# Another order of work at block 1 and at the last tile, without eight unused matmuls

**Trace summary.** One profiled execution on the slowest core, in us unless ns is written; L12 is line 12 of the kernel. 1 busy time (PEld: TensorE's weight loads), 2 busy tenths in 40 slices (PEclk: granted clock), 3 DMA queues, 4 the chain that ended last, 5 costly groups with the idle time before them and its releaser, 6 DMA issues.

```text
span 438.4 us, 7415 instructions; the slowest of 8 cores (435.3 to 438.4 us)
## 1 busy us (share of the span) xinstructions
PE 404.5 (92%) x2434; PEld 220.1 (50%) x2448; DVE 235.4 (54%) x410; ACT 182.2 (42%) x323; POOL 108.3 (25%) x147
## 2 busy tenths in 40 slices
PE   0269799999999999999999999999999999999993
PEld 0234555445555565555555555554545555444441
DVE  0242664567799576942322323223227567788884
ACT  0617645887634333334222222221212222577765
POOL 1400550067400754020222122151112232300000
PEclk9987999999999999999999999999999999999997
DMA  7999997739995230085060000069910221396343
GB/s 163 213 285 340 239 161 120 187 52 146 159 168 88 40 59 2 0 108 85 2 102 1 1 1 0 1 82 159 213 76 1 84 109 54 86 322 272 161 166 154
DMA packets 28319, 51.15 MB, mean 117 GB/s; under 512 B 1551, under 2 KB 18439, under 8 KB 28265
## 3 DMA queue, kind: packets, MB, share of 16 engines
q0 software_dynamic: 17744, 18.88, 30.5%
q1 hardware_dynamic: 10393, 31.53, 22.0%
q10 hardware_dynamic: 144, 0.26, 0.2%
HBM read 60.71 MB, written 9.28 MB: 160 GB/s over the span
## 4 chain that ended last, share of the span: by engine, by line
PE 89%; DMA 6%; ACT 2%; issue 1%; DVE 1%; POOL 0%; ACTq 0%; DVEq 0%; POOLq 0%
PE pbk L377 45%; PE pbk L564 11%; PE pbk L453 7%; PE pbk L541 6%; PE pbk L536 6%; DMA w_scale<-w_ada 6%; PE pbk L475 6%; PE pbk L411 1%; PE pbk L511 1%; PE pbk L548 1%; PE pbk L556 1%; PE pbk L523 1%; PE pbk L464 1%; PE pbk L431 1%; ACT xlo L706 0%
## 5 line engine op out<-in xcount | busy, mean ns | idle before, releaser
L1026 POOL TENSOR_TENSOR mergedT<-sma,smb 128x412 bf16<-128x412 bf16 (+1 forms) x40 | 41.9, 1047 | 141.9 <-DVE smb L905 141.9
L902 DVE TENSOR_TENSOR sma<-pbk,sma 128x412 bf16<-128x412 f32 (+1 forms) x40 | 23.5, 588 | 98.1 <-PE pbk L536 97.3
L377 PE MATMUL pbk<-hT,w_ma 128*128 128x412 bf16 (+1 forms) x320 | 62.4, 338 | 0.0
L377 PE MATMUL pbk<-hT,w_mb 128*128 128x412 bf16 (+1 forms) x320 | 62.4, 337 | 0.0
L665 ACT ACTIVATE sma<-pbk 128x412 bf16<-128x412 f32 (+1 forms) x40 | 20.6, 514 | 95.7 <-PE pbk L377 95.5
L564 PE MATMUL pbk<-w_out,mergedT 128*128 128x512 bf16 x250 | 54.9, 379 | 0.3
L377 PEld LDWEIGHTS pbk<-hT,w_ma 128*128 128x128 bf16 x320 | 31.0, 97 | 25.2 <-issue 0.9
L377 PEld LDWEIGHTS pbk<-hT,w_mb 128*128 128x128 bf16 x320 | 31.2, 98 | 24.7
L564 PEld LDWEIGHTS pbk<-w_out,mergedT 128*128 128x128 bf16 x256 | 25.0, 98 | 30.1
L453 PE MATMUL pbk<-hT,w_a 128*128 128x512 bf16 (+1 forms) x156 | 31.5, 355 | 3.9 <-DVE hT L800 1.9
L541 PE MATMUL pbk<-ug,w_bab 128*128 128x412 bf16 (+1 forms) x160 | 34.5, 337 | 0.0
(11 more groups left out here) (155 smaller groups left out, 536.7 us busy)
## 6 DMA issues: line engine op xcount, KB each, us to landing
xin<-xp SPq DMA_DIRECT2D x8, 512.0 KB, 16.6
xhi<-xp SPq DMA_DIRECT2D x8, 512.0 KB, 19.3
w_f<-w_out SPq DMA_DIRECT2D x2, 2048.0 KB, 10.3
xlo<-xp SPq DMA_DIRECT2D x8, 512.0 KB, 9.7
yp<-xhi SPq DMA_DIRECT2D x8, 512.0 KB, 5.3
yp<-xlo SPq DMA_DIRECT2D x7, 512.0 KB, 2.6
w_scale<-w_ada POOLq DMA_DIRECT2D x2, 1024.0 KB, 21.9
wa_f<-w_in SPq DMA_DIRECT2D x2, 1024.0 KB, 25.5
```

Of the source, the lines that this page charges most:

```text
L377: ins = e.matmul(bk[:, 0:c1 - c0], w[:, k, j * 128:(j + 1) * 128], hT[:, k, c0:c1], start=k == 0, stop=k == 7)
L902: e.tensor_tensor(sma[n % 3][:, 0:w], bk[:, 0:w], sma[n % 3][:, 0:w], ALU.mult).then_inc(s("t1"), up("t1", (i, p)))
L1026: e.tensor_tensor(mergedT[:, i, c0:c1], sma[n][:, 0:c1 - c0], smb[n][:, 0:c1 - c0], ALU.add).then_inc(s("merged"), up("merged", (i, p)))
```

**Timings so far.**

| what | value |
|---|---|
| time, median of 3 (range) | 440.01 us (439.41 to 440.19) |
| the profiled execution | 439.93 us |
| span of its slowest core (all cores 435.3 to 438.4) | 438.4 us |
| TensorE matmul busy | 404.5 us (92%) |
| VectorE busy | 235.4 us (54%) |
| ScalarE busy | 182.2 us (42%) |
| GpSimd busy | 108.3 us (25%) |
| TensorE's share of the chain that ended last | 89% |
| mean granted TensorE clock of that core | 0.986 |

**Task.**

```python
def layer(x, c, prefix, pos0, ...):
    mod = jax.nn.silu(c) @ w_ada + b_ada
    shift, scale, gate = jnp.split(mod, 3, axis=-1)
    h = rmsnorm(x, norm_gain) * (1.0 + scale[:, None]) + shift[:, None]
    z = h @ w_in
    a, ga, u, v, gb, ma, mb = jnp.split(z, cuts, axis=-1)      # 4 x 512 | v, gb 512 | 2 x 1024
    ya, new_pool = pool_mixer(a, prefix, pos0, ...)            # trailing means of a, 128x128 map per group
    ya = ya * jax.nn.silu(ga)
    yb, new_v = spatial_gate(u, v, ...)                        # layernorm of gelu(v), triangular 128x128 maps
    yb = yb * jax.nn.silu(gb)
    merged = jax.nn.sigmoid(ma) * (ya @ w_branch_a) + jax.nn.sigmoid(mb) * (yb @ w_branch_b)
    return x + gate[:, None] * (merged @ w_out), new_pool, new_v

y = rmsnorm(layer(x, ...), final_gain)
```

**Modification.** At block 1 the eight `warm` matmuls are gone, the transposes of the second pair stand ahead of the last of the first half's matmuls, and ScalarE takes the copies of `a` at block 1 ahead of the mean squares of tiles 12 to 15. The last tile of the output takes the order of the others: its left half stands ahead of the finish of the tile before it. The output's stores all count on one semaphore in place of 17.

```diff
@@ -274,11 +274,10 @@
     order += [("X", 4), ("X", 5)] + pair(4) + [("a", 0, 0, 1), ("a", 1, 0, 1), ("X", 6), ("a", 2, 0, 1), ("a", 3, 0, 1), ("X", 7)]
-    order += [("warm", 8, 1), ("T", 1, 0), ("E", 1, 0)] + pair(6) + [("W", "shift0"), ("W", "shift1"), ("W", "v")]
-    order += [("a", g, 1, 0) for g in range(4)] + [("T", 1, 1), ("E", 1, 1)]
-    order += [("X", 8), ("X", 9)] + pair(8) + [("X", 10), ("X", 11)] + pair(10)
-    order += [("a", 0, 1, 1), ("X", 12), ("X", 13)] + pair(12) + [("a", 1, 1, 1), ("X", 14), ("X", 15)]
-    order += [("a", 2, 1, 1), ("T", 2), ("E", 2), ("a", 3, 1, 1)]
+    order += [("T", 1, 0), ("E", 1, 0)] + pair(6) + [("W", "shift0"), ("W", "shift1"), ("W", "v")]
+    order += [("a", g, 1, 0) for g in range(3)] + [("T", 1, 1), ("E", 1, 1), ("a", 3, 1, 0)]
+    order += [("X", 8), ("X", 9)] + pair(8) + [("X", 10), ("X", 11)] + pair(10) + [("a", 0, 1, 1), ("a", 1, 1, 1)]
+    order += [("X", 12), ("a", 2, 1, 1), ("T", 2), ("E", 2), ("X", 13)] + pair(12) + [("a", 3, 1, 1), ("X", 14), ("X", 15)]
     order += pair(14) + [("wa", "s"), ("a", 0, 2), ("a", 1, 2), ("T", 3), ("E", 3), ("a", 2, 2), ("a", 3, 2), ("a", 0, 3), ("a", 1, 3)]
@@ -321,10 +320,7 @@
     for n, t in enumerate(outs):
         before = [("root2", outs[n - 1]), ("fin", outs[n - 1])] if n else []
-        if t == outs[-1]:
-            order += before + [("out", t, 0), ("out", t, 1)]
-        else:
-            order += [("out", t, 0)] + before + [("out", t, 1)]
+        order += [("out", t, 0)] + before + [("out", t, 1)]
     order += [("root2", outs[-1]), ("fin", outs[-1])]
@@ -1104,12 +1100,11 @@
-                    e.dma_start(out=out, in_=x_out[t][0:rows[t], :]).then_inc(s(f"d_y{t}"), up(f"d_y{t}", 0, 16))
-        for t in [SAMPLE] + outs:
-            sp.wait_ge(s(f"d_y{t}"), 16)
+                    e.dma_start(out=out, in_=x_out[t][0:rows[t], :]).then_inc(s("d_y"), up("d_y", t, 16))
+        sp.wait_ge(s("d_y"), 16 * 17)
```

More of the change, by code:

```diff
@@ L1096, in sp_program @@
                 sp.wait_ge(s("y_s"), at("y_s", 0))
-                e.dma_start(out=ys, in_=x_out[SAMPLE][:, :]).then_inc(s(f"d_y{SAMPLE}"), up(f"d_y{SAMPLE}", 0, 16))
+                e.dma_start(out=ys, in_=x_out[SAMPLE][:, :]).then_inc(s("d_y"), up("d_y", SAMPLE, 16))
             elif stage == "out" and at_ == [8, 0]:
@@ L1106, in sp_program @@
                     sp.wait_ge(s("y_left"), at("y_left", t))
-                    e.dma_start(out=out[:, 0:512], in_=x_out[t][:, 0:512]).then_inc(s(f"d_y{t}"), up(f"d_y{t}", 0, 16))
+                    e.dma_start(out=out[:, 0:512], in_=x_out[t][:, 0:512]).then_inc(s("d_y"), up("d_y", t, 16))
                 else:
                     sp.wait_ge(s("y"), at("y", t))
-                    e.dma_start(out=out, in_=x_out[t][0:rows[t], :]).then_inc(s(f"d_y{t}"), up(f"d_y{t}", 0, 16))
-        for t in [SAMPLE] + outs:
-            sp.wait_ge(s(f"d_y{t}"), 16)
+                    e.dma_start(out=out, in_=x_out[t][0:rows[t], :]).then_inc(s("d_y"), up("d_y", t, 16))
+        sp.wait_ge(s("d_y"), 16 * 17)
         sp.wait_ge(s("d_y_right"), 16)
```

**Outcome.** Run time went down by 0.87%.

The kernel after takes 436.00 us (435.81 to 436.16, 4 runs), against 439.86 us before in the same comparison (4 runs): 3.86 us less, a ratio of 0.9913 with a 95% interval of 0.9895 to 0.993.

The account below looks back on a forecast made before the run. TensorE was taken to bound the kernel where the change acts: 1.73 + 0.9 + 1.76 = 4.4 us saved, less 0.3 us, plus 0.2 us at the last tile, for 435.7 us, range 434.3 to 437.6 us.

Parts of the forecast that it names:

- TensorE bounds the kernel there, and the weights land in time: First projection to last tile: time leaving TensorE's chain at block 1 leaves the total, if the following weights have landed.
- The unused matmuls, 1.73 us: Block 1: eight unused matmuls stand in TensorE's chain with 1.73 us; transposes of already scaled tiles can replace them.
- The copy of the second pair's transposes, 0.9 us: Block 1: TensorE's wait for the copy to hT, about 0.9 us, gets covered by one group's matmuls.
- The wait for the bank, 1.76 us: Block 2's transposes waited 1.76 us for ScalarE, which took mean squares before the copy emptying their bank; copy now first.
- What comes back, 0.3 us: Block 3: tiles 14 and 15, scaled later against TensorE's work, hold up the transposes; 0.3 us taken off the gain.
- The three terms: Savings on TensorE's chain at blocks 1 and 2: 1.73, 0.9 and 1.76 us, summed to 4.4 us.
- The last tile, 0.2 us: Last output tile: left half handled earlier gains 0.2 us, despite the previous tile's long ScalarE pass and later store.
- The way to a slower kernel, by the clock: Without unused matmuls TensorE falls to 0.50 clock, costing 6 us, about 441.7 us; any slowdown over 0.2% had chance 0.05.

**Why the prediction was right, and which terms were off.**

**The main cause.** The kernel became 3.86 us faster because, between block 0's projection and shift's matmuls, TensorE had stood on three things in series that it didn't need: eight unused matmuls, a wait for a copy of transposes, and a wait for a bank that ScalarE emptied late. This stretch fell from 29.61 to 26.34 us on the slowest core, and the 360.03 us behind it did not change at all. Behind them the last tile gave 0.45 us up to ScalarE's last scaling.

**TensorE bounds the kernel there, and the weights land in time: right for the slowest cores.** With each part of the change at block 1 tried alone, the stretch became shorter by a time of its own: 1.73 us without the unused matmuls, 0.87 us with the transposes moved, 1.09 us with the copies moved. In the kernel after, no wait for the weights of shift or of v stands ahead of their matmuls.

**The unused matmuls, 1.73 us: right for the slowest cores.** Taken out alone, they shortened the stretch by 1.73 us, with the granted clock at 1.00. That the two tiles behind them were already scaled did not hold on every core: where block 0's matmuls ran at the full clock, TensorE now waits for that scaling, 0.51 and 1.91 us on two cores of the kernel after.

**The copy of the second pair's transposes, 0.9 us: right.** With the transposes alone moved ahead of the last group's matmuls, the stretch fell by 0.87 us.

**The wait for the bank, 1.76 us: right as a wait, and it vanished.** The mechanism is the order on one engine: ScalarE took the squares of tiles 12 and 13 ahead of the copy (squares from 52.59 and 53.63 us, about 1.05 us each, the copy from 54.67 us on the slowest core before), though the bank was full. The Trainium skill, page "Perfetto Trace Analysis", section "Tensor Engine Instruction (MATMUL, LD_WEIGHTS)", says that ScalarE, VectorE and GpSimd are strict FIFO. The rows agree: with the copies alone put ahead, 1.76 us became none.

**What comes back, 0.3 us: mis-sized, this is the step that failed.** The three terms make 1.73 + 0.87 + 1.76 = 4.36 us, and the stretch fell by 3.27 us, so 1.09 us came back. The largest piece is block 3's transposes, which lost 0.6 us to tiles 14 and 15: they last from 58.21 to 60.77 us, 2.56 us against 1.95 us before. With the square of tile 14 alone put ahead of the last copy, that piece was gone and the stretch was 25.72 us. With the copies alone moved, these transposes took 2.55 us too, so the order on ScalarE makes this piece. The prediction had named this place and given it half its size. Two pieces it had not seen, and that no part of the change shows alone: block 2's transposes last 0.27 us longer and the second pair's 0.12 us. Both now catch up with VectorE's scaling. For block 2, this scaling starts as GpSimd's root for it ends, and GpSimd had been issuing the loads of shift and v until then:
```profile
44.50 2.36 POOL L987 DMA_DIRECT2D w_shift<-w_ada  x2
...
47.60 0.76 POOL L985 DMA_DIRECT2D w_v<-w_in  x1
...
48.43 0.19 POOL L958 TENSOR_SCALAR rr<-ss 128x2 f32<-128x2 f32 x1
...
49.59 2.98 DVE L756 TENSOR_SCALAR xn<-xhi,rr 128x1024 bf16<-128x1024 f32 x4 [1.05 <-POOL rr L960]
```
That is the timeline of the kernel after, core 5. It shows the order of these things; that moving the loads would give back the 0.27 us was not tried. The last 0.1 us is spread over small gaps.

**The last tile, 0.2 us: mis-sized the other way.** Up to ScalarE's last scaling it gave 0.45 us, and the kernel before with only the last tile's order changed gained as much there (3.04 us from the last matmul's end, against 3.52 us). The prediction feared that the long last pass of the tile before (1.15 us on ScalarE) would now stand ahead of the right half's square. It does, and it even begins later against the last matmul: 0.50 us behind that matmul's end (at 427.55 us) after, 0.30 us ahead of it (at 431.07 us) before. What pays is that the left half's square and the small operation behind it now stand ahead of that pass. Before, they stood between the pass and the right half's square and took 1.24 us there (431.82 to 433.06). So 1.24 us went, 0.80 us came back, and 0.44 us remain. The prediction also charged the later store of the tile before, and whether that costs is open: from the last scaling to the end of the span it is 3.68 us after and 3.81 us before on the slowest cores, but over all eight cores the mean rose from 3.66 to 3.80 us.

**The sum.** What came back was 0.8 us more than the prediction took off, and the last tile gave 0.25 us more, so the two errors partly offset each other: 4.4 - 0.3 + 0.2 = 4.3 us was forecast, and 3.86 us was measured, for 436.0 us against 435.7 us. So a part of the closeness is luck.

**The way to a slower kernel, by the clock: it did not come.** The prediction's rival was that without the unused matmuls TensorE would fall back to a granted clock of 0.50. It was 1.00 on every core from 38 us to the end of the stretch, before and after. With the unused matmuls alone removed, TensorE was busy for 18.27 of the 22 us from 38 to 60 us, and its clock there was 1.00. The Trainium skill, page "TensorE: Matmul & The Clock Gate", section "What's actually happening", says that the array's clock is throttled to 1.2 GHz by default and that activity releases it. The trace agrees on the two levels: 0.50 from 32 to 36 us on the slowest core before, 1.00 from 38 us.

**What to carry to other kernels.**

Where one engine bounds a stretch and several waits stand on it in series, each can be priced by its own row; but their sum was more than the gain here, as the engines that feed it were given slack by those same waits. Before the prices are summed, follow the feeders (here square, root and scaling) to the next place where they meet the bounding engine: 4.36 us of waits went, and 1.09 us came back there.

An engine that serves both the next stage's input and the emptying of banks should take first what someone is already waiting for; here that order was worth 1.76 us of wait for 0.6 us lost later, 1.09 us net when tried alone.

**What the runs showed that was not expected.**

The gain depends on how the core started. The granted clock from 32 to 38 us lay between 0.55 and 1.00 on the cores before, and by it block 0's matmuls of a ended between 38.0 and 41.6 us. On the cores that had the full clock there, the gain is smaller. From the end of block 0's matmuls of a to shift's first matmul, the two such cores took 30.01 and 30.30 us before, and the two of the kernel after took 27.24 and 28.05 us, with waits of 0.51 and 1.91 us for VectorE's scaling ahead of the first transposes; the slowest core of each fell from 29.45 to 26.18 us. The shortest span fell only from 435.3 to 432.5 us (2.8 us), the longest from 438.4 to 434.3 us (4.1 us). The shortest one of the kernel after, core 0, shows what bounds it now in its chain of waits (start us, us, what):
```profile
32.76 20.92 DMA xhi<-xp
...
53.82 0.30 ACT xn L587
```
On that core the load of a tile of x, landed at 53.7 us, sets the pace of block 3 through square, root and scaling; on core 6, the other early one, it is such a load too, landed at 53.5 us. Before, the chain of an early core, core 2, passed over TensorE and the engines that feed it there, and over no load. So the change moved the early cores to the loads, while TensorE still bounds the late ones. The spread of the spans shrank from 3.1 to 1.8 us.
